# Two column tiles of a weight chunk interleaved element by element

## The edit

The host swaps two dimensions inside each chunk: of two neighbouring 128-column tiles, element n of the first now lies beside element n of the second. Tile `c, q` is then read at every second element, 8 bytes apart. That holds for all chunks whose weights are stationary; the value chunks (`v`, `av`, `av2`) and the modulation chunks (`ada`) keep their order. ScalarE, VectorE and the DMAs handle a chunk element by element as before.

```diff
+def paired(half):
+    return half.rearrange("p (c n q) -> p c q n", n=P, q=2)
+
+def paired_halves(chunk):
+    return chunk.rearrange("p (h c n q) -> p h c q n", h=2, n=P, q=2)
...
         def project(step, x, parts=None):
-                hi, lo = (w.rearrange("p (k n) -> p k n", k=KT) for w in split(step, half))
+                hi, lo = (paired(w) for w in split(step, half))
...
-                    m = product(out[:, half * T:(half + 1) * T], (hi[:, kt, :], lo[:, kt, :]),
+                    m = product(out[:, half * T:(half + 1) * T], (hi[:, kt // 2, kt % 2], lo[:, kt // 2, kt % 2]),
                                 (x[0][:, kt, :], x[1][:, kt, :]), kt == 0, kt == KT - 1)
...
             elif kind == "wb":
-                    hi, lo = (w.rearrange("p (n k m) -> p n k m", n=2, k=4) for w in split(step, half))
+                    hi, lo = (w.rearrange("p (n c m q) -> p n c q m", n=2, m=P, q=2) for w in split(step, half))
...
             elif kind == "w2":
-                    hi, lo = split(step, kt)
+                    hi, lo = (paired(w) for w in split(step, kt))
...
-                                    (hi[:, n * P:(n + 1) * P], lo[:, n * P:(n + 1) * P]),
+                                    (hi[:, n // 2, n % 2], lo[:, n // 2, n % 2]),
...
         def project_unsplit_first(step, x, ready):
-            w = raw[:, slot2(c), :].rearrange("p (h k n) -> p h k n", h=2, k=KT)
+            w = paired_halves(raw[:, slot2(c), :])
...
+def in_pairs(chunks):
+    layers, count, p, size = chunks.shape
+    w = chunks.reshape(layers, count, p, size // PAIR, 2, P).transpose(0, 1, 2, 3, 5, 4)
+    return w.reshape(chunks.shape)
...
+    for kind in chunks:
+        if kind not in ("ada", "v", "av"):
+            chunks[kind] = in_pairs(chunks[kind])
...
+    for kind in chunks2:
+        if kind != "av2":
+            chunks2[kind] = in_pairs(chunks2[kind])
```

More of the change, by code:

```diff
@@ L502, in project_first @@
             slot = MAIN1.index(step) % SPLIT
-            hi, lo = (w[:, slot, :].rearrange("p (h k n) -> p h k n", h=2, k=KT) for w in (w_hi, w_lo))
+            hi, lo = (paired_halves(w[:, slot, :]) for w in (w_hi, w_lo))
             for kt in range(KT):
@@ L506, in project_first @@
                 for half in range(2):
-                    m = product(out[:, half * T:(half + 1) * T], (hi[:, half, kt, :], lo[:, half, kt, :]),
+                    m = product(out[:, half * T:(half + 1) * T], (hi[:, half, kt // 2, kt % 2], lo[:, half, kt // 2, kt % 2]),
                                 (x[0][:, kt, :], x[1][:, kt, :]), kt == 0 and half == 0, kt == KT - 1,
@@ L673, in tensor @@
                 for half in range(2):
-                    hi, lo = (w.rearrange("p (n k m) -> p n k m", n=2, k=4) for w in split(step, half))
+                    hi, lo = (w.rearrange("p (n c m q) -> p n c q m", n=2, m=P, q=2) for w in split(step, half))
                     for n in range(2):
                         for kt in range(4):
-                            m = product(MB[2 * i + half][:, n * T:(n + 1) * T], (hi[:, n, kt, :], lo[:, n, kt, :]),
+                            m = product(MB[2 * i + half][:, n * T:(n + 1) * T], (hi[:, n, kt // 2, kt % 2], lo[:, n, kt // 2, kt % 2]),
                                         (o_hi[:, kt, :], o_lo[:, kt, :]), kt == 0, kt == 3)
@@ L701, in tensor @@
                 pe.wait_ge(s_hid, N + 1)
-                parts = [split(step, kt) for kt in range(2)] if i == FP - 1 else ()
+                parts = [[paired(w) for w in split(step, kt)] for kt in range(2)] if i == FP - 1 else ()
                 for b in range(4) if i == FP - 1 else ():
@@ L1561, in project_unsplit @@
             for half in range(2):
-                w = raw_half(step, half).rearrange("p (k n) -> p k n", k=KT)
+                w = paired(raw_half(step, half))
                 for kt in range(KT):
-                    m = pe.matmul(out[:, half * T:(half + 1) * T], w[:, kt, :], x[:, kt, :],
+                    m = pe.matmul(out[:, half * T:(half + 1) * T], w[:, kt // 2, kt % 2], x[:, kt, :],
                                   start=kt == 0, stop=kt == KT - 1)
@@ L1575, in project_unsplit_first @@
                 for half in range(2):
-                    m = pe.matmul(out[:, half * T:(half + 1) * T], w[:, half, kt, :], x[:, kt, :],
+                    m = pe.matmul(out[:, half * T:(half + 1) * T], w[:, half, kt // 2, kt % 2], x[:, kt, :],
                                   start=kt == 0 and half == 0, stop=kt == KT - 1, skip_group_check=True)
@@ L1599, in project_ahead @@
                     for half in range(2):
-                        m = pe.matmul(out[:, half * T:(half + 1) * T], w[:, half, kt, :], uw[:, kt, :],
+                        m = pe.matmul(out[:, half * T:(half + 1) * T], w[:, half, kt // 2, kt % 2], uw[:, kt, :],
                                       start=kt == 0 and half == 0, stop=kt == KT - 1, skip_group_check=True)
@@ L1635, in accumulate_last @@
             sums = bank(("rms", norm)) if norm % 2 == 0 else MB[0]
-            parts = [split(step, kt) for kt in range(2)]
+            parts = [[paired(w) for w in split(step, kt)] for kt in range(2)]
             for b in range(4):
```

## The program it belongs to

```python
def mixer(u, w_in, ...):
    z = u @ w_in
    ...
    y_a = mlstm_branch(...) @ w_a
    y_b = dilated_attention(qkv_a, slopes).astype(u.dtype) @ w_b
    ...
    return (jax.nn.sigmoid(g_a) * y_a + jax.nn.sigmoid(g_b) * y_b) @ w_out

def swiglu(u, w1, w3, w2):
    return (jax.nn.silu(u @ w1) * (u @ w3)) @ w2

# second block, per layer
    proj = h @ w_in[i]
    ...
    x = x + mixed @ w_out[i]
    g, u = jnp.split(h @ w_up[i], [D_FF_2], axis=-1)
    ...
    x = x + (jax.nn.silu(g) * u) @ w_down[i]
```

## Where the time went without the edit

| | |
|---|---|
| median of 3 runs | 1971.8 us |
| span of the profiled execution | 1975.4 us (of the three timed runs the nearest is 1975.47 us) |
| TensorE matmul busy | 1911.1 us, 97% of the span, 15,666 matmuls |
| TensorE weight load busy | 1825.2 us, 92%, 15,666 loads |
| VectorE, ScalarE busy | 1426.3 us (72%), 1038.9 us (53%) |
| chain that ended last | PE 80%, DVE 12%, ACT 4%, issue 2%, DMA 2% |
| mean granted TensorE clock | 0.989 |
| DMA | 358.98 MB, mean 182 GB/s |

### One profiled run, no edit

One profiled execution on the slowest core, in us unless ns is written; L12 is line 12 of the kernel. 1 busy time (PEld: TensorE's weight loads), 2 busy tenths in 40 slices (PEclk: granted clock), 3 DMA queues, 4 the chain that ended last, 5 costly groups with the idle time before them and its releaser, 6 DMA issues.

```text
span 1975.4 us, 37190 instructions
## 1 busy us (share of the span) xinstructions
PE 1911.1 (97%) x15666; PEld 1825.2 (92%) x15666; DVE 1426.3 (72%) x2581; ACT 1038.9 (53%) x1601; POOL 23.2 (1%) x36
## 2 busy tenths in 40 slices
PE   6999999999999999999999999999999999999998
PEld 5998999999999999999999988879999988899998
DVE  7877586687668876776775568996755689967665
ACT  3664465454446644664444435665655445665554
POOL 1100000000002000000000000000000000000000
PEclk8999999999999999999999999999999999999999
DMA  8555555548663564555465534332655343325552
GB/s 325 203 177 199 205 188 182 188 187 301 256 232 134 188 229 162 196 181 193 171 256 193 203 135 173 127 107 88 230 185 190 129 151 135 121 86 193 191 189 89
DMA packets 52770, 358.98 MB, mean 182 GB/s; under 512 B 5995, under 2 KB 8651, under 8 KB 9980
## 3 DMA queue, kind: packets, MB, share of 16 engines
q1 hardware_dynamic: 52476, 356.54, 50.5%
q10 hardware_dynamic: 128, 0.07, 0.0%
HBM read 355.41 MB, written 1.08 MB: 180 GB/s over the span
## 4 chain that ended last, share of the span: by engine, by line
PE 80%; DVE 12%; ACT 4%; issue 2%; DMA 2%; SPq 0%; ACTq 0%; DVEq 0%
PE projected L484 35%; PE projected L1546 18%; PE mixed L484 7%; PE mixed L1546 6%; PE projected L1564 2%; DVE W L2157 2%; DVE w_lo L401 2%; PE mixed L646 2%; DVE w_lo L1488 1%; PE projected L1600 1%; DMA w_mod<-in_first_ada_dram 1%; PE mixed L1699 1%; PE mixed L1672 1%; PE mixed L550 1%; PE mixed L563 1%
## 5 line engine op out<-in xcount | busy, mean ns | idle before, releaser
L401 DVE TENSOR_TENSOR w_lo<-raw,w_hi 128x1024 fp32r<-128x1024 f32 x340 | 409.3, 1226 | 211.4 <-ACT w_hi L751 210.2
L751 ACT ACTIVATE w_hi<-raw 128x1024 fp32r<-128x1024 f32 x338 | 349.6, 1056 | 294.6 <-PE projected L484 243.5
L484 PE MATMUL projected<-u_hi,w_hi 128*128 128x256 f32 x1728 | 485.3, 281 | 6.7 <-DVE w_lo L401 3.6
L484 PE MATMUL projected<-u_lo,w_hi 128*128 128x256 f32 x1728 | 479.4, 277 | 0.0
L484 PE MATMUL projected<-u_hi,w_lo 128*128 128x256 f32 x1728 | 479.2, 277 | 0.0
L484 PEld LDWEIGHTS projected<-u_hi,w_hi 128*128 128x128 f32 x1728 | 325.2, 188 | 11.4 <-issue 10.1
L484 PEld LDWEIGHTS projected<-u_hi,w_lo 128*128 128x128 f32 x1728 | 325.0, 188 | 0.0
L484 PEld LDWEIGHTS projected<-u_lo,w_hi 128*128 128x128 f32 x1728 | 324.9, 188 | 0.0
L1488 DVE TENSOR_TENSOR w_lo<-raw,w_hi 128x1024 fp32r<-128x1024 f32 x200 | 241.0, 1222 | 112.0 <-ACT w_hi L1845 111.9
L1845 ACT ACTIVATE w_hi<-raw 128x1024 fp32r<-128x1024 f32 x200 | 206.8, 1054 | 135.4 <-PE projected L1546 107.7
L1546 PE MATMUL projected<-u_hi,w_hi 128*128 128x256 f32 x960 | 270.8, 282 | 0.7 <-DVE w_lo L1488 0.7
(11 more groups left out here) (399 smaller groups left out, 3862.5 us busy)
## 6 DMA issues: line engine op xcount, KB each, us to landing
raw<-in_stream_dram SPq DMA_DIRECT2D x324, 1024.0 KB, 4.9
w_mod<-in_first_ada_dram SPq DMA_DIRECT2D x8, 1024.0 KB, 14.9
band<-bias_rows SPq DMA_DIRECT2D x1, 3072.0 KB, 14.3
x<-in_xT_dram SPq DMA_DIRECT2D x1, 1024.0 KB, 5.0
out_dram<-uf SPq DMA_DIRECT2D x4, 256.0 KB, 2.5
tri<-in_tri_dram SPq DMA_DIRECT2D x2, 384.0 KB, 4.3
c<-in_c_dram SPq DMA_DIRECT2D x1, 512.0 KB, 6.5
mask<-in_mask_dram SPq DMA_DIRECT2D x1, 384.0 KB, 25.6
```

The costliest lines, as they stand in the source:

```text
L401: eng.tensor_tensor(part(w_lo, step, half), raw_half(step, half), part(w_hi, step, half).bitcast(F32), ALU.subtract).then_inc(s_lo_dve, 1)
L484: m = pe.matmul(out, a, b, start=start and n == 0, stop=stop and n == 2, **kw)
L751: act.activation(part(w_hi, step, half), raw_half(step, half), ACT.Copy).then_inc(s_hi, 1)
```

## On the chip

New time over old: 1.024, so slower.

The changed kernel takes 2020.55 us (median of 4 runs, 2018.63 to 2021.38) against 1973.63 us before: a ratio of 1.024, 95% interval 1.0216 to 1.0264. It is slower by 47 us. The profiled execution took 2021.38 us, its span is 2019.4 us, and its mean clock is 0.992 against 0.989, so the clock isn't the cause.

A forecast was written before the change was run, and what follows sets the result against it. The prediction took TensorE to bound the kernel: 11,900 matmuls x 6 ns is about 71 us, less a fifth that returns nothing, so some 58 us off, giving 1,914 us, range 1,850 to 1,995.

The forecast's parts named there:

- TensorE bounds the kernel: Whole kernel: TensorE is 80% of the chain that ended last and never rests in its dense stretches.
- the reading of the excess: Both blocks' MLPs: 6 to 11 ns per matmul above 106.7 ns, from load and moving read disturbing each other in SBUF.
- two reads that walk in step: Weight load and moving read each walk 1,024 bytes, ending the overtaking once per matmul; most of the excess goes.
- nothing moves if only the load's own pace counts: Matmuls with changed weight loads: time stays the same; within 0.5% had chance 0.15.
- The count and the share: About 11,900 matmuls (10,176 plus about 1,700); a fifth lies where vector or DMA work ends the wait, returning nothing.
- the price per matmul: Matmuls with changed weight loads: mean from about 116 ns to 110 ns, 6 ns less each.
- The way to the other side: Strided load touches twice as many SBUF lines; excess grows by half, 5 ns each, 60 us, about 2,030 us; slower 0.27.

## Review

### Why the prediction was wrong

The main cause of the outcome: reading the stationary tile at every second element makes its weight load slower, and with 256 moving columns in fp32r this slower load, not the moving read, paces the stream of matmuls. The prediction had the kernel faster, at 1,914 us; it took 2,020.55. The step from one matmul to the next went from 113.3 ns (first block's MLPs) and 117.8 ns (second block's) to 120.0 ns in both; a load went from 188 to 194 ns. Three runs show it. With the moving operand halved to 128 columns a matmul still cost 111.1 ns with contiguous chunks and 117.2 to 119.4 ns with interleaved ones. With steps of 1, 2, 4 and 8 elements between the columns of a load, all else equal, it cost 113.4, 120.0, 235.5 and about 241 ns, and the load 188, 194, 332 and 338 ns. With four tiles interleaved in every chunk, so that every load steps by four elements, the kernel took 3,379.5 us.

Point by point:

- That TensorE bounds the kernel, at 80% of the chain, and that only the weight loads' addresses change, held.
- The step that failed is the reading of the excess. The prediction took the 6 to 11 ns per matmul above 256 columns' 106.7 ns as the load and the moving read disturbing each other in SBUF, and expected two reads that walk in step to lose it. It set the moving columns as the only floor and never asked what the load alone needs. That is about 111 ns for a contiguous load (128 moving columns left 111.1 ns), just under the pace, and 117 to 119 ns for an interleaved one. So the change removed nothing and lifted the load's need to that of the moving read or past it.
- The excess itself doesn't hang on the 128-column load beside it. In the trace of the kernel before, the gate projections move the same 256 columns against a load of only 16 columns, which takes 94 ns, and still step by 2.77 us / 24 = 115.4 ns; with 512 moving columns the excess roughly doubled, to 17 to 20 ns over twice the 106.7 ns. It goes with the moving columns. Moving the activations to other offsets against interleaved weights left 120.0 to 121.7 ns, so no collision showed there either; with contiguous weights the offset was not varied.
- The prediction also said that nothing moves if only the load's own pace counts. The load's own pace does count, and it isn't fixed: it depends on the step of its addresses.
- The count and the share were sized well: there are 11,904 such matmuls, and about 11,900 were forecast. Summed from one matmul's start to the next where TensorE didn't pause in either trace, the first block's products with stationary weights went from 802.0 to 842.8 us (7,021 steps) and the second block's from 530.5 to 545.2 us (4,542 steps): 55 us, a mean of 115.2 ns before and 120.0 after. The span grew by 44.0 us, so about a fifth came back in waits that ended sooner; the prediction had taken a fifth. In the sum, the price per matmul was wrong: 6 ns less was forecast, 4.8 ns more was measured.
- The way to the other side was forecast at 2,030 us with a chance of 0.27: a strided load touching twice as many lines. Its time is near the 2,020.55 us measured, but its mechanism, a moving read held up twice as often, is not what the runs show: with 512 moving columns, where the moving read does set the pace, interleaving cost nothing (230.1 against 233.2 ns). So the nearness is luck. Its sum also took no fifth off, and the range, which ended at 1,995 us, left this way out altogether.

The trace of the kernel before had the load's need. A small product in plain fp32 has only 2 moving columns and a load of 128, and its matmuls start 111 to 112 ns apart. The first two lines are its groups (192 ns is a load's duration from start to end, and the loads overlap); the other two are the gate projections:

```profile
L637 PE MATMUL projected<-vsum,W 128*128 128x2 f32 x96 | 11.7, 250 | 3.9 <-issue 3.9
L637 PEld LDWEIGHTS projected<-vsum,W 128*128 128x128 f32 x96 | 11.4, 192 | 4.9 <-issue 4.9
...
L484 PEld LDWEIGHTS mixed<-u_hi,wgate_hi 128*16 128x16 f32 x16 | 1.5, 94 | 0.3
...
44.49 2.77 PE mixed L484 x24
```

The Trainium skill, "TensorE: Matmul & The Clock Gate", section "LDWEIGHTS (loading the stationary operand)", puts a load's ns at its columns divided by 1.2, which gives an estimate of 106.7 ns for 128; the 111.1 ns with half the moving columns is near it. The Trainium skill, "SBUF — State Buffer", section "Who interferes with whom", says that TensorE reads the moving operand and the weights through two independent ports; the absence of a loss from interleaving at 512 columns and the 120.0 ns at another offset of u agree with it and speak against a collision.

On the step, the Trainium skill, "SBUF — State Buffer", section "Specifications (TRN2)", says that SBUF is read in 16-byte lines and that at least two accesses must hit a line for full bandwidth. The doubling between step 2 (two fp32 elements in a line) and step 4 (one) agrees. Step 2 is not free here, though: it costs 2.2 to 6.7 ns per matmul, and the measurement decides.

What stays open. Contiguous loads run at two paces, 113.3 and 117.8 ns, and not by block: between 53 and 112 us the first block's projections run at both in turn, with the same u and the same two weight buffers, and so do projections of the second block. Nothing here explains that, nor why a moving fp32r column costs more than the one cycle that the prediction counted (115.4 ns for 256 columns against 106.7). A load of one repeated column cost 116.7 ns per matmul; as that lies between the two paces, it says little of what such a load needs.

### What to carry to other kernels

Before changing how a stationary operand lies in SBUF, find what each of the two reads needs alone: halve the moving operand once and see whether the time follows, or look in the trace for matmuls with few moving columns and for loads with few columns. Where the load needs nearly as long as the moving read, as with 128 columns against 256 in fp32r, keep its columns contiguous; a step of two fp32 elements cost 2 to 6% per matmul here, and a step of four doubled it. A load that hides under a longer matmul (512 columns, or plain fp32) could be strided by two for nothing here, but in plain fp32 not by four (219 against 239 ns).

### What was unexpected of the hardware

- The load's price is a cliff, not a slope: 113.4, 120.0, 235.5 and 241 ns per matmul at steps of 1, 2, 4 and 8 elements.
- Halving the moving columns from 256 to 128 returned almost nothing (113.3 to 111.1 ns per matmul), and neither did cutting the load from 128 columns to 16 (115.4 ns): the two needs lie side by side.
- In the changed kernel the interleaved products run at one pace wherever TensorE doesn't wait, 120.0 ns, where contiguous loads have two, 113.3 and 117.8 ns.
